# Weight subtractions on GpSimd cut into pieces of 256 columns, on one Trainium2 core

## The chip, the core and the metric

The kernel runs on one core of one Trainium2 chip. Five engines work side by side and meet only at semaphores: PE (TensorE, matrix products), DVE (VectorE), ACT (ScalarE), POOL (GpSimd) and SP (SyncE, which issues the DMAs here). The metric is device time in microseconds (us); lower is better. A profile of one execution shows when each instruction began and how long it took. "Span" is the time from the first to the last instruction of that execution.

## What is computed

One inference step of a two-layer encoder for 512 prompt tokens and 32 sample tokens, 544 columns in all, with a model width of 1024. Layer 0 mixes a short gated convolution with sparse attention, layer 1 is a recurrent block; both go on with cross-attention into 256 memory tokens and a gated feed-forward network of width 2816:

```
z = rmsnorm(x, g_mix) @ w_in
x = x + mixer(z) @ w_out            # layer 0: gated conv + sparse attention, layer 1: RG-LRU
x = x + mem_attn(rmsnorm(x, g_x), mem_k, mem_v, w_xq, w_xo)
val, g = split(rmsnorm(x, g_ffn) @ w_up)
x = x + (gelu(causal_conv(g)) * val) @ w_down
```

Nearly all the work is in the products with weights. All are float32.

## The kernel before

**Weights in chunks.** The weights are cut into 237 chunks of 128 rows of output, each 128 partitions by 1024 columns (eight blocks of 128 inputs), by 1408 for `w_down` (eleven blocks), or by 1280 where a small recurrent gate matrix rides behind. A product in float32 is built from three products of a rounded kind: with W = WHI + WLO and x = xh + xl it is WHI·xh + WHI·xl + WLO·xh. So each chunk passes through four stations, in two buffers (even and odd chunks):

1. SP loads it into `WRAW` (L399). It waits for `lo_done` of the chunk two before, since that frees the buffer.
2. ACT rounds it into `WHI` (L572). It waits for the load, and for PE to be through with the chunk two before (`chunk_done`).
3. POOL subtracts, `WLO = WRAW - WHI` (`lo`, L508), once ACT has counted `hi_done` up.
4. PE multiplies (L1087; L1296 to L1298 and L1305 to L1309 for the values of the memory tokens). It waits for `lo_done`.

A chunk of 1024 columns is 48 matmuls on PE (24 for one of the memory keys, 12 for one of the memory values).

**Halves.** In the chunks of `IN_HALVES` (the second part of the input projection, the memory values, the recurrent block's chunks and a few more) stations 2 to 4 work on two cuts, columns 0 to 512 and the rest, each with a count of its own. Elsewhere a chunk is one cut.

**The engines' orders** are written out by hand, each in its own block; an engine executes its instructions in that order. POOL does nothing but these subtractions, in chunk order, and in the two cross-attentions twelve other subtractions (`MKL`, `HL`, `QLOW`). DVE does the rest of the elementwise work: it adds results to the residual stream `X` (L1898, L1918), makes the low part `XL` (L1609, L1666) and sums squares `SQA` (L1614), computes the convolution taps of the feed-forward network `YB` (L2054, L2055), its gate `H` (L2058, L2059, L2062) and low part `HL` (L2064), and in the recurrent block the taps (L2123, L2125), the scan (L2150), the gating (L2159) and its low part (L2166). ACT's roundings of weights stand in its order between gelu, exponentials and square roots, and so can be late when one of these waits for DVE.

**Stages** in order of time, of the profiled execution: input projection with the indexer (0 to 174 us), memory values and attention (to 258), output projection (to 298), cross-attention (to 429), feed-forward network (to 826; its `w_up` chunks to 562, `w_down` to 628, then both again), recurrent block (to 987; in its last part chunks of the memory values are woven between chunks of its gate), and output projection, cross-attention and feed-forward network of layer 1.

Of the kernel before, what the change touches and what calls it, by code (L numbers as in the profile page):

```python
# [47 lines left out]
ALU = mybir.AluOpType  # L48
# [54 lines left out]
def parts(c, cols, halved=False):  # L103

    return [(1, 0, 512), (2, 512, cols)] if halved or c in IN_HALVES else [(2, 0, cols)]
# [59 lines left out]
def build(nc, a, o, scratch, bands):  # L165

    ctx = ExitStack()
    with ctx:
# [9 lines left out]
        def pack(start, limit, items):  # L178

            out = []  # L180
            for name, shape, dt in items:
                out.append(at(name, shape, dt, start))
                start += size(shape, dt)
            assert start <= limit, (items[0][0], start, limit)
            return out
# [16 lines left out]
        WRAW = pack(W_AT, C_AT, [("WRAW0", [P, CHUNK_MAX], F32), ("WRAW1", [P, CHUNK_MAX], F32)])  # L202
        WHI = pack(W_AT + 2 * CHUNK_MAX * 4, C_AT, [("WHI0", [P, CHUNK_MAX], F32R), ("WHI1", [P, CHUNK_MAX], F32R)])
        WLO = pack(W_AT + 4 * CHUNK_MAX * 4, C_AT, [("WLO0", [P, CHUNK_MAX], F32R), ("WLO1", [P, CHUNK_MAX], F32R)])
# [57 lines left out]
        WHIf = [w[:].bitcast(F32) for w in WHI]  # L262
# [24 lines left out]
        def query_high(tiles, u):  # L287

            return tiles[:, :, 2 * u + 1, 0:PROMPT]

        def value_split(tiles, pair):

            return tiles[:, 4 * pair:4 * pair + 4:2, 0:2 * MEM].rearrange("p u (k n) -> p u k n", k=2)

        def value_pair(pair):

            return MV[:, :, 512 * pair:512 * pair + 512].rearrange("p k (u n) -> p u k n", u=2)
# [17 lines left out]
        def sem(name):  # L315
            return ctx.enter_context(nc.semaphore(name))
# [3 lines left out]
        hi_done, lo_done, chunk_done, evicted = sem("hi_done"), sem("lo_done"), sem("chunk_done"), sem("evicted")  # L320
# [179 lines left out]

        @block.gpsimd
        def _(pool):
            def lo(c, cols, parity, halved=False):

                cuts = parts(None, cols, halved)
                for n, first, last in cuts:
                    pool.wait_ge(hi_done, c * 2 + n)
                    pool.tensor_tensor(WLO[parity][:, first:last], WRAW[parity][:, first:last], WHIf[parity][:, first:last],  # L508
                                       ALU.subtract).then_inc(lo_done, 2 // len(cuts))

            def keys_rest(l, pair):

                if pair == 0:
                    pool.wait_ge(keys_stored, 16 * l + 16)
                pool.wait_ge(key_high, 2 * l + pair + 1)
                pool.tensor_tensor(MKL[:, 4 * pair:4 * pair + 4, :], MK[:, 4 * pair:4 * pair + 4, :],
                                   MKHf[:, 4 * pair:4 * pair + 4, :], ALU.subtract).then_inc(key_low, 1)

            def values_rest(l, pair):
                pool.wait_ge(value_high, 2 * l + pair + 1)  # L520
                pool.tensor_tensor(value_split(HL, pair), value_pair(pair), value_split(HHf, pair),
                                   ALU.subtract).then_inc(value_low, 1)

            def queries_rest(l, u):
                pool.wait_ge(query_rounded, 4 * l + u + 1)
                pool.tensor_tensor(QLOW[:, 2 * u:2 * u + 2, 0:PROMPT], QX[:, 2 * u:2 * u + 2, 0:PROMPT], query_high(HHLf, u),
                                   ALU.subtract).then_inc(query_rest, 1)

            def cross(l):
                c0 = C0[f"xq{l}"]  # L530
                for m in range(8):
                    lo(c0 + m, COLS[c0 + m], (c0 + m) % 2)
                    if m in (2, 3):
                        keys_rest(l, m - 2)
                    if m in (3, 4):
                        values_rest(l, m - 3)
                    if m in (5, 7):
                        queries_rest(l, (m - 5) // 2)

            c = 0  # L540
            while c < N_CHUNKS:
                if c in (C0["xq0"], C0["xq1"]):
                    cross(int(c == C0["xq1"]))
                    c += 8
                    continue
                halved = c in IN_HALVES
                stop = min(x for x in (C0["xq0"], C0["odd"], C0["out_odd"], C0["xq1"], N_CHUNKS) if x > c)
                pair, n = COLS[c:c + 2], 0
                while c + 2 * n + 2 <= stop and COLS[c + 2 * n:c + 2 * n + 2] == pair and all(
                        (c + 2 * n + k in IN_HALVES) == halved for k in range(2)):  # L550
                    n += 1
                if n == 0:
                    lo(c, COLS[c], c % 2, halved)
                    c += 1
                    continue
                with pool.Fori(0, n) as i:
                    for k in range(2):
                        lo(i * 2 + (c + k), pair[k], (c + k) % 2, halved)
                c += 2 * n
            assert c == N_CHUNKS  # L560
# [1841 lines left out]
```

## Time and profile before

| | us |
|---|---|
| median of 3 runs | 1567.36 (1566.84 to 1568.86) |
| the profiled execution | 1569.01 |
| its span | 1567.2 |
| PE busy | 1551.7 (99%) |
| DVE busy | 988.1 (63%) |
| POOL busy | 668.7 (43%) |
| ACT busy | 641.3 (41%) |

A matmul's record is longer than the time until the next one can start, so a busy PE shows only its larger gaps. The granted clock of PE is full through the span but for one stretch of 3.4 us near 214 us. "Idle before" behind a row is the time that its engine did nothing ahead of it, with what ended that.

### The profile page before, as it was taken

To read this page: it belongs to the slowest core of one execution; us is meant where nothing else is said; L and a number is where in the kernel's file an instruction comes from. 1 tells how busy PE (TensorE), PEld (TensorE's weight loads), DVE (VectorE), ACT (ScalarE), POOL (GpSimd) and SP (SyncE) were. 2 spreads that over 40 slices of the span, in tenths; PEclk is the share of its full clock that TensorE was granted. 3 is DMA by queue.
4 is the path that set the end of the run, shared out by engine and by line. 5 is a ranking of instruction groups with operands and counts; after the bars stand their busy time and mean duration, and the time that the engine had idled before them with its cause. 6 is when DMAs were issued, how large, how long until landed. Compare 5 with 4: busy or idle time off the path is not lost.

```text
span 1567.2 us, 30879 instructions
## 1 busy us (share of the span) xinstructions
PE 1551.7 (99%) x11966; PEld 1490.0 (95%) x11966; DVE 988.1 (63%) x1408; ACT 641.3 (41%) x954; POOL 668.7 (43%) x318
## 2 busy tenths in 40 slices
PE   9999999999999999999999999999999999999999
PEld 7889848998999999999999998999899999999999
DVE  7798885776665564555657879757657552055530
ACT  6332464546443332333335675445543332133321
POOL 4345622471343433343435757554143334343442
PEclk9999999999999999999999999999999999999999
DMA  5343421340322232222223333334122223222222
GB/s 205 131 144 104 129 81 42 108 149 27 121 81 94 80 111 77 81 81 93 96 80 104 105 102 121 105 112 148 39 83 84 91 89 104 68 89 88 91 93 95
DMA packets 42393, 153.89 MB, mean 98 GB/s; under 512 B 5632, under 2 KB 6656, under 8 KB 41032
## 3 DMA queue, kind: packets, MB, share of 16 engines
q1 hardware_dynamic: 42312, 152.75, 29.2%
q8 instruction: 58, 0.95, 0.3%
q14 instruction: 23, 0.19, 0.0%
HBM read 145.53 MB, written 9.30 MB: 99 GB/s over the span
## 4 chain that ended last, share of the span: by engine, by line
PE 83%; DVE 7%; issue 4%; ACT 3%; POOL 2%; DMA 0%; POOLq 0%; SPq 0%; DVEq 0%; ACTq 0%
PE PS L1087 74%; PE AX L1087 3%; POOL WLO L508 2%; DVE TB L2123 1%; DVE SC L1726 1%; ACT PX L843 1%; PE AX L1475 1%; PE AX L1333 1%; PE PS L1365 1%; DVE RB L2125 1%; PE AX L1387 1%; DVE SC L1709 0%; DVE M L1708 0%; PE AX L1142 0%; PE AX L1255 0%
## 5 line engine op out<-in xcount | busy, mean ns | idle before, releaser
L508 POOL TENSOR_TENSOR WLO<-WRAW,WHI 128x1024 fp32r<-128x1024 f32 (+3 forms) x302 | 637.8, 2122 | 881.5 <-ACT WHI L572 881.3
L572 ACT ACTIVATE WHI<-WRAW 128x1024 fp32r<-128x1024 f32 (+3 forms) x302 | 268.8, 911 | 575.7 <-PE PS L1087 544.8
L1087 PE MATMUL PS<-XH,WHI 128*128 128x272 f32 (+1 forms) x2128 | 443.8, 290 | 1.4 <-DVE XL L1666 1.3
L1087 PE MATMUL PS<-XH,WLO 128*128 128x272 f32 (+1 forms) x2128 | 440.1, 288 | 0.0
L1087 PE MATMUL PS<-XL,WHI 128*128 128x272 f32 (+1 forms) x2128 | 437.7, 287 | 0.0
L1087 PEld LDWEIGHTS PS<-XH,WHI 128*128 128x128 f32 x2128 | 337.3, 188 | 8.6 <-issue 3.7
L1087 PEld LDWEIGHTS PS<-XL,WHI 128*128 128x128 f32 x2128 | 337.1, 188 | 0.0
L1087 PEld LDWEIGHTS PS<-XH,WLO 128*128 128x128 f32 x2128 | 335.3, 188 | 0.0
L1087 PE MATMUL PS<-HH,WHI 128*128 128x272 f32 x1216 | 252.5, 289 | 1.3 <-POOL WLO L508 1.2
L1087 PE MATMUL PS<-HL,WHI 128*128 128x272 f32 x1216 | 251.1, 288 | 0.0
L1087 PE MATMUL PS<-HH,WLO 128*128 128x272 f32 x1216 | 251.1, 288 | 0.0
L1087 PEld LDWEIGHTS PS<-HH,WHI 128*128 128x128 f32 x1216 | 190.2, 188 | 3.4 <-POOL WLO L508 2.6
L1087 PEld LDWEIGHTS PS<-HL,WHI 128*128 128x128 f32 x1216 | 190.0, 188 | 0.0
L1087 PEld LDWEIGHTS PS<-HH,WLO 128*128 128x128 f32 x1216 | 189.9, 188 | 0.0
L1898 DVE TENSOR_TENSOR X<-PS,X 128x544 f32 (+1 forms) x48 | 34.8, 724 | 154.1 <-PE PS L1087 154.1
L1609 DVE SCALAR_TENSOR_TENSOR XL<-X,PR,XH (+1 forms) x40 | 86.7, 2169 | 47.8 <-ACT XH L585 47.8
L2054 DVE SCALAR_TENSOR_TENSOR YB<-GB,PR,YB 128x548 f32<-128x548 f32 x44 | 72.3, 1643 | 52.5 <-ACT YB L911 52.5
L2064 DVE TENSOR_TENSOR HL<-H,HH 128x544 f32 (+1 forms) x44 | 76.8, 1745 | 40.1 <-ACT HH L920 40.1
L916 ACT ACTIVATE GE<-YB 128x548 f32<-128x548 f32 x44 | 29.1, 661 | 113.0 <-DVE YB L2055 113.0
L911 ACT ACTIVATE YB<-GB,PR 128x548 f32<-128x548 f32 x44 | 37.3, 847 | 37.6 <-DVE GB L2052 37.6
L1637 DVE TENSOR_TENSOR GB<-PS,RSTD 128x32 f32<-128x32 f32 x42 | 8.0, 192 | 67.3 <-PE PS L1087 67.3
L920 ACT ACTIVATE HH<-H 128x544 f32 (+1 forms) x44 | 29.0, 659 | 33.6 <-DVE H L2062 33.6
(328 smaller groups left out, 1854.2 us busy)
## 6 DMA issues: line engine op xcount, KB each, us to landing
WRAW<-in_w_in_even SPq DMA_DIRECT2D x29, 512.0 KB, 3.3
WRAW<-in_w_up0a SPq DMA_DIRECT2D x22, 512.0 KB, 3.2
WRAW<-in_w_up0b SPq DMA_DIRECT2D x22, 512.0 KB, 3.2
WRAW<-in_w_up1a SPq DMA_DIRECT2D x22, 512.0 KB, 3.2
WRAW<-in_w_up1b SPq DMA_DIRECT2D x22, 512.0 KB, 3.2
WRAW<-in_w_mv SPq DMA_DIRECT2D x16, 512.0 KB, 3.3
WRAW<-in_w_xq SPq DMA_DIRECT2D x16, 512.0 KB, 3.2
WRAW<-in_w_xo SPq DMA_DIRECT2D x16, 512.0 KB, 3.2
```

Source lines behind the costliest of these rows:

```text
L508: pool.tensor_tensor(WLO[parity][:, first:last], WRAW[parity][:, first:last], WHIf[parity][:, first:last], ALU.subtract).then_inc(lo_done, ...
L572: act.activation(WHI[parity][:, first:last], WRAW[parity][:, first:last], ACT.Copy).then_inc(hi_done, 2 // len(cuts))
L843: act.activation(px[0:nq, i, :], score_bank(s, i // 2)[0:nq, 256 * (i % 2):256 * (i % 2) + 256], ACT.Exp, scale=STAT[:, 1, i:i + 1] if XUN ...
L911: act.activation(YB[:], GB[:, 4:4 + TG], ACT.Identity, scale=par("f_w", f * 3 + (3 * q0 + 2)), bias=par("f_b", f + q0)).then_inc(gconv0, 1)
L916: act.activation(GE[:], YB[:], ACT.Gelu_apprx_tanh).then_inc(gelu_done, 1)
L920: act.activation(HH[:, f, :], H32[:], ACT.Copy).then_inc(hh_ready, 1)
L1087: ins = pe.matmul(dst, w, x, start=first, stop=last)
L1333: ins = pe.matmul(out, v, PTS[0:w, j % 2, n, kb, :, 0:nq], start=kb == 0, stop=kb == kbs - 1)
L1609: dve.scalar_tensor_tensor(XL[:, m, :], X[:, m, :], par(g, m + g0), XHf[:, m, :], ALU.mult, ALU.subtract).then_inc(xl_ready, 1)
L1898: dve.tensor_tensor(halves(X[:, m, :]), PS[:, (t0 + k) % 2, :, 0:H], halves(X[:, m, :]), ALU.add).then_inc(evicted, 1)
L2054: link(dve.scalar_tensor_tensor(YB[:], GB[:, 3:3 + TG], par("f_w", f * 3 + (3 * q0 + 1)), YB[:], ALU.mult, ALU.add))
L2064: dve.tensor_tensor(HL[:, f, :], H32[:], HHf[:, f, :], ALU.subtract).then_inc(hl_ready, 1)
```

## The change

Every call of `lo` writes its cut in pieces of at most 256 columns, one POOL instruction each. The semaphore `lo_done` is counted up by the last piece alone, by the same amount as before; the wait for `hi_done` stands once ahead of the cut. A chunk of 1024 columns becomes four instructions, a half of 512 two, a second half of 768 three, and a chunk of 1408 six (five of 256 and one of 128). Nothing else is changed; the twelve other subtractions of POOL stay whole.

```diff
-            def lo(c, cols, parity, halved=False):
+            def lo(c, cols, parity, halved=False, piece=256):
 
                 cuts = parts(None, cols, halved)
                 for n, first, last in cuts:
                     pool.wait_ge(hi_done, c * 2 + n)
-                    pool.tensor_tensor(WLO[parity][:, first:last], WRAW[parity][:, first:last], WHIf[parity][:, first:last],
-                                       ALU.subtract).then_inc(lo_done, 2 // len(cuts))
+                    for at_ in range(first, last, piece):
+                        w = slice(at_, min(at_ + piece, last))
+                        ins = pool.tensor_tensor(WLO[parity][:, w], WRAW[parity][:, w], WHIf[parity][:, w], ALU.subtract)
+                    ins.then_inc(lo_done, 2 // len(cuts))
```

POOL's order where the feed-forward network goes from `w_up` to `w_down`; _54 to _59 number the two buffers of each kind, and "x4" is so many like it in a row. This is a piece of the difference:

```order
-L508 TENSOR_TENSOR WLO_59<-WRAW_55,WHI_57 128x1408
+L510 TENSOR_TENSOR WLO_58<-WRAW_54,WHI_56 128x256 x4
+L558 REGISTER_ALU
+L558 COMPARE_AND_BRANCH
+L558 UNCONDITIONAL_BRANCH
+L558 ISA
+L510 TENSOR_TENSOR WLO_59<-WRAW_55,WHI_57 128x256 x5
+L510 TENSOR_TENSOR WLO_59<-WRAW_55,WHI_57 128x128
```

The last chunk of `w_up` now ends in four pieces, and the first chunk of `w_down` is six instructions where it was one; PE waits for the sixth.

POOL's order in the loop over the end of the recurrent block, gate and value chunks in halves, before:

```order
L508 TENSOR_TENSOR WLO_59<-WRAW_55,WHI_57 128x512
L507 REGISTER_ALU
L508 TENSOR_TENSOR WLO_59<-WRAW_55,WHI_57 128x512
L507 ISA
L508 TENSOR_TENSOR WLO_58<-WRAW_54,WHI_56 128x512
```

And now:

```order
L510 TENSOR_TENSOR WLO_59<-WRAW_55,WHI_57 128x256 x2
L507 REGISTER_ALU
L510 TENSOR_TENSOR WLO_59<-WRAW_55,WHI_57 128x256 x2
L507 ISA
L510 TENSOR_TENSOR WLO_58<-WRAW_54,WHI_56 128x256 x2
```

Each half is two instructions, with no wait between them. No other engine's order changes.

## Rows read from the trace of the kernel before

**Rows 1.** The page: busy us of each engine, and the chain that ended last.

```profile
PE 1551.7 (99%) x11966; PEld 1490.0 (95%) x11966; DVE 988.1 (63%) x1408; ACT 641.3 (41%) x954; POOL 668.7 (43%) x318
...
PE 83%; DVE 7%; issue 4%; ACT 3%; POOL 2%; DMA 0%; POOLq 0%; SPq 0%; DVEq 0%; ACTq 0%
```

**Rows 2.** Waits: who waited for whom, total us, times, longest.

```profile
PEld PS L1087 <- POOL WLO L508: 8.0, 13, 2.1
...
PE AX L1333 <- DVE MV L1794: 1.7, 1, 1.7
...
PE PS L1087 <- POOL WLO L508: 1.2, 2, 0.7
PE AX L1296 <- POOL WLO L508: 1.2, 2, 0.6
...
PE PS L1087 <- DVE MK L1768: 0.4, 1, 0.4
PE AX L1255 <- DVE IQ L1852: 0.4, 1, 0.4
```

**Rows 3.** Groups by form, DVE: names, shape, count | busy us, mean ns | idle before.

```profile
L2064 DVE TENSOR_TENSOR HL<-H,HH 128x544 f32 x40 | 73.9, 1847 | 37.2 <-ACT HH L920 37.2
...
L2064 DVE TENSOR_TENSOR HL<-H,HH 128x544 fp32r<-128x544 f32 x4 | 2.9, 725 | 2.9 <-ACT HH L920 2.9
```

**Rows 4.** Timeline of POOL, two halves in a row: start us, us, instruction.

```profile
180.43 2.54 POOL L508 TENSOR_TENSOR WLO<-WRAW,WHI 128x512 fp32r<-128x512 f32 x2 [2.67 <-ACT WHI L572]
```

**Rows 5.** Timelines of ACT and POOL, steady part of `w_up`.

```profile
700.38 1.06 ACT L572 ACTIVATE WHI<-WRAW 128x1024 fp32r<-128x1024 f32 x1 [0.20 <-PE PS L1087]
...
701.59 2.40 POOL L508 TENSOR_TENSOR WLO<-WRAW,WHI 128x1024 fp32r<-128x1024 f32 x1 [3.63 <-ACT WHI L572]
```

**Rows 6.** Timelines of POOL, DVE and PE, end of the recurrent block.

```profile
968.27 7.45 POOL L508 TENSOR_TENSOR WLO<-WRAW,WHI 128x512 fp32r<-128x512 f32 x4 [1.45 <-ACT WHI L572]
...
971.10 1.74 DVE L2159 TENSOR_TENSOR RB<-RG,RB 128x544 f32<-128x544 f32 x1
972.76 1.82 DVE L2166 TENSOR_TENSOR HL<-RB,HH 128x544 fp32r<-128x544 f32 x1
974.50 1.80 DVE L2159 TENSOR_TENSOR RB<-RG,RB 128x544 f32<-128x544 f32 x1
...
974.05 0.39 PE L1087 MATMUL PS<-XH,WHI 128*128 128x272 f32 x1
```

**Rows 7.** Timelines of POOL, DVE and PE, first chunk of `w_down`.

```profile
557.85 3.22 POOL L508 TENSOR_TENSOR WLO<-WRAW,WHI 128x1408 fp32r<-128x1408 f32 x1 [3.93 <-ACT WHI L572]
...
558.65 3.01 DVE L2054 SCALAR_TENSOR_TENSOR YB<-GB,PR,YB 128x548 f32<-128x548 f32 x1 [1.05 <-ACT YB L911]
...
563.32 0.19 DVE L2058 TENSOR_TENSOR H<-GE,RSTD 128x32 f32<-128x32 f32 x1 [0.73 <-ACT GE L916]
...
562.06 0.41 PE L1087 MATMUL PS<-HH,WHI 128*128 128x272 f32 x2
```

**Rows 8.** Timelines of POOL, DVE and PE, third chunk of `w_xo`.

```profile
390.04 2.41 POOL L508 TENSOR_TENSOR WLO<-WRAW,WHI 128x1024 fp32r<-128x1024 f32 x1 [20.01 <-ACT WHI L572]
...
390.87 2.16 DVE L1609 SCALAR_TENSOR_TENSOR XL<-X,PR,XH  x1 [1.25 <-ACT XH L585]
...
393.08 0.29 PE L1087 MATMUL PS<-HH,WHI 128*128 128x272 f32 x1
```

**Rows 9.** Attention: timelines of DVE and PE; busy us by engine, then PEclk.

```profile
206.82 2.58 DVE L1712 TENSOR_SCALAR MB<-SC 128x512 bf16<-128x512 f32 x1
...
213.24 0.65 PE L1333 MATMUL AX<-PTS,VT 128*64 128x512 f32 x2 [1.73 <-DVE MV L1794]
...
213.24:217.55 4.31, 4.31 (x14) 1.64 (x15) 3.21 (x14) 1.96 (x7) 1.35 (x1) 0.60 0.36 122
```

**Rows 10.** Output projection of layer 0: timeline of DVE; waits between 280 and 293 us.

```profile
276.31 2.21 DVE L1609 SCALAR_TENSOR_TENSOR XL<-X,PR,XH 128x544 fp32r<-128x544 f32 x1 [0.89 <-ACT XH L585]
...
ACT KST L646 <- DVE KRC L1782: 8.1, 2, 4.1
```

## Prediction, made before the changed kernel was run

> **What bounds the kernel.** I read the busy shares and the chain first, then PE's waits, then the timelines of POOL and DVE wherever PE takes up a new weight chunk with little to spare. PE is busy for 99% of the span and makes up 83% of the chain that ended last [rows 1]. So nothing that makes POOL or DVE faster is worth more than PE's idle time, 15.5 us (span less busy), of which part is the start and the end. What can be lost has no such bound: every place where POOL hands a chunk to PE just in time. The wait table shows that there are such places: PE's weight load waited for the subtraction 13 times, 8.0 us in all, PE itself four times, 2.4 us [rows 2].
>
> **What the subtraction shares with DVE.** The low part HL of 544 columns takes DVE 725 ns in one form and 1847 ns on average in the other [rows 3]. The long ones overlap a subtraction of POOL. At the end of the recurrent block the pattern is bare: four halves on POOL in a row take 7.45 us, and DVE's instructions, each with two inputs in SBUF, start at 971.10, 972.76 and 974.50, so 1.7 us apart [rows 6]. The two engines take turns, one instruction each. Two halves in a row that nothing disturbs take 2.54 us, 1.27 each [rows 4]. A whole `w_down` chunk takes 3.22 us [rows 7]; by the difference, 1.95 us for 896 columns, POOL holds the turn for 2.18 ns a column, 0.56 us for 256 columns and 1.12 for 512, and 0.14 us of each instruction is its own. A turn of DVE is then 1.74 less 1.12, 0.62 us.
>
> **The change, part by part.** *The pieces themselves.* Each added instruction costs POOL 0.14 us where nobody waits: 0.42 us on a chunk of 1024, 0.14 on a half, 0.70 on one of 1408. For most chunks it is hidden: in the steady part POOL's idle time began at 697.96 (701.59 less 3.63), and PE took that chunk up, and so freed the next buffer for ACT, near 700.2 [rows 5], 2.2 us later. Two things queue behind a late `lo_done`: PE, and on SP the load into the same buffer with all loads behind it.
>
> *The turns.* Where DVE has work waiting, each piece is now followed by a turn of DVE. DVE waits for 0.56 us at most in place of up to 3.07 us, and POOL gives up as many turns as there are gaps between pieces in which DVE has something to do. In the steady part of the feed-forward network that is at most two or three a chunk, 0.42 + 2 x 0.62 = 1.7 us against the 2.2 us of cover [rows 5]: hidden. It shows in four kinds of places.
>
> (1) First chunk of `w_down`, four times. POOL starts at 557.85 and ends at 561.07, PE takes the chunk at 562.06: 0.99 us to spare [rows 7]. In pieces: a to 558.41, b 558.55 to 559.11; YB, asked for at 558.65, has its turn to 559.73; c to 560.29; the next YB to 560.91; d to 561.47, e 561.61 to 562.17. The gate's first product, 0.73 us behind the gelu [rows 7], comes now near 561.8 and has its short turn; f from 562.3 to 562.6, and PE starts at 562.75 or so. That is 0.7 us late, and 1.3 if the gate's second product slips in ahead of f. I take 0.8 (the first order, with a share of the second), so 3.2 us; ends 0 and 5.2.
>
> (2) Third chunk of `w_xo`, twice. POOL 390.04 to 392.45, PE at 393.08 [rows 8]. XL waits from 390.87; with it and the sum of squares right behind it, two turns are given up before the last piece: 2.41 + 0.42 + 2 x 0.62 = 4.07, so 394.1, or 393.8 since a handed-over turn hides the 0.14. PE is 0.7 late: 1.5 us for both; ends 0 and 2.0.
>
> (3) The end of the recurrent block. Three halves stand in a row ahead of the PE start at 974.05 [rows 6], each with one turn of DVE, 1.74 us. With two pieces a half it is two turns as long as DVE has work, and the burst there has six instructions (scan, gating and low parts): 3 x 0.62 = 1.9 us. The same figure comes once more 13 us later, with one instruction less: 1.4. Together 3.3; lower end 3 x 2 x 0.14 = 0.8 if DVE's burst runs out, upper end 3.8. This is on the path: PE waits for POOL there already, 1.2 us [rows 2].
>
> (4) Some six places where the spare time is 0.05 to 0.3 us and no burst stands by (the second chunk of the program, the first of the index scores, three halves of the recurrent block): 0.1 us each, 0.5 in all, ends 0 and 1.
>
> *What is gained.* (5) In the attention the mask MB waits out a whole subtraction, 2.58 us [rows 9], and PE is idle for 1.73 us at 213.24 behind DVE; then its clock is granted at 0.60 over 4.3 us, that is 3.4 us at 1.2 GHz in place of 2.4 [rows 9]. With DVE 1.7 to 3 us earlier the exponentials and the memory values come earlier; what is late next is ACT's copy PTS, about 1.2 us ahead of now. Gain 1.2 us; another 1.1 if PE's shorter pause spares it the lower clock (half of 3.4 us would be 1.7, but not all of it is matmul-bound). I take 2.2, ends 0.5 and 2.8. (6) At 285 and 292 us PE waits for POOL, 1.2 us [rows 2], because ACT's rounding stood behind KST, which waited 8.1 us for KRC on DVE [rows 10], and KRC behind an XL of 2.21 us that waited for POOL [rows 10]. Here POOL takes longer, but starts over 2 us earlier: 1.2 gained, ends 0 and 1.2. (7) PE's waits for MK and IQ, 0.4 each [rows 2], and 0.2 of smaller ones: 1.0, ends 0.3 and 1.2.
>
> **The sum.** Lost 3.2 + 1.5 + 3.3 + 0.5 = 8.5 us, gained 2.2 + 1.2 + 1.0 = 4.4: 4.1 us longer. From the profiled execution, 1569.0 us, that gives 1573.1; it lies 1.65 above the median, so I predict 1571.5 for the median.
>
> **Rivals.** *No handover between queued pieces (chance 0.15).* If POOL's next piece keeps the turn, DVE gains nothing and POOL pays 0.14 a piece: (1) and (2) stay inside their spare time, (3) costs 0.8, (4) 0.5, gains none: +1.3 us, 1568.7. Against it: between the halves of [rows 6] DVE did get its turn each time. For it: those halves have a semaphore wait between them, the pieces have none.
> The Trainium skill's "GPSIMD Engine Reference" (2.1 Instruction dispatch) says that a core of GpSimd begins the next instruction as soon as its own share of the last is done; taken so, no gap is left for DVE. By that rule the sum is this rival's; no row of before shows two subtractions with nothing between them beside a waiting DVE.
>
> *The relief wins (0.08).* It decides at (1) and (3): if PE's late starts there stay under 0.3 us each, because a DVE instruction that comes later than I place it misses the turn, the losses are 1.2 + 0.5 + 1.5 + 0.5 = 3.7 and with gains of 5.2 the time is 1565.9; with (3) gone too, 1564.4. For it: the places of (1) depend on a few tenths of a us. Against it: 0.99 us less 0.70 leaves only 0.29 for the first turn.
>
> *Turns lost at half the places (0.17).* The handover is as I say, but the collisions cost 6 us in place of 8.5, or the gains reach 5.4 and the losses 7: 1569. Nothing decides against it but the timelines' tenths.
>
> *The change does nothing.* POOL's order shows the pieces; 0.01.
>
> **How the numbers follow.** My forecast has the rest, 0.59: 1570.5 to 1575. About 3.1 us, 0.2%, is what a measurement of this kernel can tell from no change. The range takes in the rivals at 1568.7 and 1569 and leaves out most of the relief: 1567 to 1575.8. Slower by over 0.2% is my forecast with little taken off, 0.57; within 0.2% the first and the third rival and a tail of the others, 0.37; faster by over 0.2% needs gains of over 5 us with losses under 2: 0.06.
>
> **What would show it.** Each step has its row after. POOL: pieces of about 0.7 us, of 1.2 where DVE is busy, and some 669 + 110 us busy. DVE: HL and YB near 1.3 us or less in the mean, busy down by 60 us or more. PE idle by POOL near 562, 760, 1297 and 1497 (0.7 each), near 393 and 1130 (0.7 each), and in the recurrent block's end up to 2 us each in two places. No pause over 0.6 us near 213, no clock of 1.2 GHz there, none at 285 and 292. I am wrong if DVE's instructions are still as long (no handover), if POOL's pieces take 0.9 us or more where DVE is idle (then every chunk is late, and the loss is tens of us), or if the four places of (1) show no idle.

## The result, and the profile after

| | us, median | lowest to highest | runs |
|---|---|---|---|
| before | 1567.97 | 1566.84 to 1568.86 | 6 |
| after | 1578.56 | 1576.08 to 1581.22 | 6 |
| predicted | 1571.5 | range 1567.0 to 1575.8 | |

The changed kernel is slower: ratio 1.007, 95% interval 1.006 to 1.008. The sign was forecast, the size was not: 10.6 us in place of 4.1, and outside the range. The six executions of the changed kernel also lie 5 us apart, those of before 2 us. The profiled execution of the changed kernel is the shortest of its six, 1576.08 us with a span of 1574.3.

The page after, busy us of each engine and the chain (compare [rows 1]):

```profile
PE 1549.6 (98%) x11964; PEld 1488.5 (95%) x11966; DVE 866.5 (55%) x1408; ACT 643.3 (41%) x954; POOL 872.8 (55%) x1036
...
issue 33%; PE 31%; POOL 31%; DVE 3%; ACT 1%; POOLq 1%; DMA 0%; SPq 0%; DVEq 0%; ACTq 0%
```

DVE is busy for 122 us less and POOL for 204 us more. (The prediction said some 110; what is above that is turns given up, which lie inside POOL's records.) PE's own work is the same (1549.6 against 1551.7 us of records), and the span is 7.1 us longer: nearly all that DVE won was time that nobody waited for. POOL has gone from 2% of the chain to 31%, and "issue", time in which the engine waited for nothing that the profile shows, from 4% to 33%; these are shares of one chain of work and not what a step costs.

Waits after, PE's on POOL and the largest new one on DVE (compare [rows 2]; columns as there):

```profile
PE PS L1089 <- POOL WLO L510: 6.8, 12, 1.3
...
PE AX L1298 <- POOL WLO L510: 3.7, 4, 1.3
...
PE AX L1165 <- DVE SQA L1648: 2.2, 1, 2.2
...
PE AX L1089 <- POOL WLO L510: 0.9, 1, 0.9
```

PE waited for POOL 2.4 us before and 11.4 now (6.8 + 3.7 + 0.9). The row with SQA is new and does not name POOL at all; it becomes the main thing below.

Groups by form, DVE's low part HL after (compare [rows 3]):

```profile
L2066 DVE TENSOR_TENSOR HL<-H,HH 128x544 f32 x40 | 30.9, 773 | 37.6 <-ACT HH L922 37.6
```

1847 ns have become 773. POOL's pieces by form:

```profile
L510 POOL TENSOR_TENSOR WLO<-WRAW,WHI 128x256 fp32r<-128x256 f32 x988 | 830.6, 872 | 682.4 <-ACT WHI L574 682.4
```

A piece takes 872 ns in the mean. The timelines of POOL and PE at the start of the program:

```profile
12.96 8.88 POOL L510 TENSOR_TENSOR WLO<-WRAW,WHI 128x256 fp32r<-128x256 f32 x8 [4.24 <-ACT WHI L574]
...
21.99 0.49 PE L1089 MATMUL AX<-XH,WHI 128*128 128x272 f32 x2 [0.87 <-POOL WLO L510]
```

Eight pieces beside DVE's sums of squares take 8.88 us, 1.1 each, so POOL gave DVE a turn in nearly every gap. PE takes chunk 2 at 21.99, 0.87 us late; before, that chunk had 1.4 us to spare.

The first chunk of `w_down` and the third of `w_xo` (compare [rows 7, 8]), POOL, DVE and PE:

```profile
558.69 4.91 POOL L510 TENSOR_TENSOR WLO<-WRAW,WHI 128x256 fp32r<-128x256 f32 x6 [3.02 <-ACT WHI L574]
...
559.55 1.16 DVE L2056 SCALAR_TENSOR_TENSOR YB<-GB,PR,YB 128x548 f32<-128x548 f32 x1 [1.05 <-ACT YB L913]
...
562.63 0.60 DVE L2060 TENSOR_TENSOR H<-GE,RSTD 128x32 f32<-128x32 f32 x1 [0.73 <-ACT GE L918]
...
563.65 0.52 PE L1089 MATMUL PS<-HH,WHI 128*128 128x272 f32 x2 [0.53 <-POOL WLO L510]
...
389.95 3.79 POOL L510 TENSOR_TENSOR WLO<-WRAW,WHI 128x256 fp32r<-128x256 f32 x4 [19.66 <-ACT WHI L574]
...
390.84 1.13 DVE L1611 SCALAR_TENSOR_TENSOR XL<-X,PR,XH  x1 [1.25 <-ACT XH L587]
...
393.88 0.51 PE L1089 MATMUL PS<-HH,WHI 128*128 128x272 f32 x2 [0.64 <-POOL WLO L510]
```

The prediction let the six pieces end 4.75 us behind their start (557.85 to 562.6) and PE begin 4.9 behind it; they took 4.91, and PE began 4.96 behind (563.65). It put the four at 3.8 (390.04 to 393.8); they took 3.79.

The end of the recurrent block (compare [rows 6]), POOL, DVE and PE:

```profile
969.57 9.43 POOL L510 TENSOR_TENSOR WLO<-WRAW,WHI 128x256 fp32r<-128x256 f32 x8 [1.52 <-ACT WHI L574]
...
970.63 1.29 DVE L2152 TENSOR_TENSOR_SCAN RB<-RA,RB 128x544 f32<-128x544 f32 x1
971.84 1.19 DVE L2161 TENSOR_TENSOR RB<-RG,RB 128x544 f32<-128x544 f32 x1
972.94 1.26 DVE L2168 TENSOR_TENSOR HL<-RB,HH 128x544 fp32r<-128x544 f32 x1
...
962.49 0.52 PE L1089 MATMUL PS<-XH,WHI 128*128 128x272 f32 x2 [1.30 <-POOL WLO L510]
...
972.49 0.50 PE L1298 MATMUL AX<-WHI,MH 128*128 128x512 f32 x1 [0.96 <-POOL WLO L510]
974.84 0.50 PE L1298 MATMUL AX<-WHI,MH 128*128 128x512 f32 x1 [0.70 <-POOL WLO L510]
977.18 0.52 PE L1089 MATMUL PS<-XH,WHI 128*128 128x272 f32 x2 [0.68 <-POOL WLO L510]
```

Four halves take 9.43 us where they took 7.45. DVE's starts are 1.1 to 1.2 us apart, 1.7 before: one turn for each 256 columns. PE is late at 962 too, which the prediction did not list.

**The new wait.** The scaled query QX of the first cross-attention, timelines of DVE, POOL and PE after:

```profile
320.29 7.11 DVE L1936 SCALAR_TENSOR_TENSOR QX<-QX,PR,SQA 128x544 f32<-128x544 f32 x2
...
318.13 2.83 POOL L510 TENSOR_TENSOR WLO<-WRAW,WHI 128x256 fp32r<-128x256 f32 x4
320.91 2.43 POOL L523 TENSOR_TENSOR HL<-MV,HH 128x1024 fp32r<-128x1024 f32 x1
323.29 2.83 POOL L510 TENSOR_TENSOR WLO<-WRAW,WHI 128x256 fp32r<-128x256 f32 x4
...
329.99 1.18 PE L1165 MATMUL AX<-SQA,CST 128*128 128x272 f32 x4 [2.16 <-DVE SQA L1648]
```

The same line's twelve instructions together, with min, median and max ns:

```profile
L1936 DVE SCALAR_TENSOR_TENSOR QX<-QX,PR,SQA x12: 774/784/6410, 320.3 to 1094.0; 128x544 f32<-128x544 f32 x12
```

The first QX takes 6.41 us where it takes 0.78 undisturbed. It starts at 320.29, in the last of four pieces, and ends at 326.70, 0.6 us behind the last of the next four (326.1): five POOL instructions in a row began in that time and none let it in. Nor are they stretched, as those that give a turn are: 2.43 us for the whole HL, 0.7 for each piece. DVE had lost its turn until POOL ran out of work. PE then waited 2.16 us.

### The profile page after: what moved, and what is told of

Same layout as the page of the kernel before. It is cut to its first block, busy times and chain, and to the rows that moved or that the text cites. A ratio compares the mean times of both kernels' runs of the same rounds, so it can differ in the third digit from the quotient of the medians.

```text
span 1574.3 us, 31423 instructions
## 1 busy us (share of the span) xinstructions
PE 1549.6 (98%) x11964; PEld 1488.5 (95%) x11966; DVE 866.5 (55%) x1408; ACT 643.3 (41%) x954; POOL 872.8 (55%) x1036
## 4 chain that ended last, share of the span: by engine, by line
issue 33%; PE 31%; POOL 31%; DVE 3%; ACT 1%; POOLq 1%; DMA 0%; SPq 0%; DVEq 0%; ACTq 0%
POOL WLO L510 30%; PE PS L1089 26%; PE AX L1089 1%; PE AX L1389 1%; PE PS L1367 1%; PE AX L1335 1%; PE AX L1307 1%; PE AX L1308 0%; POOLq L558 0%; PE AX L1311 0%; DVE QX L1936 0%; DMA X<-in_x 0%; PE AX L1257 0%; ACT WHI L574 0%; DVE KRC L1784 0%
## 5 line engine op out<-in xcount | busy, mean ns | idle before, releaser
L510 POOL TENSOR_TENSOR WLO<-WRAW,WHI 128x256 fp32r<-128x256 f32 x1020 | 844.0, 859 | 682.4 <-ACT WHI L574 682.4
L2056 DVE SCALAR_TENSOR_TENSOR YB<-GB,PR,YB 128x548 f32<-128x548 f32 x44 | 45.2, 1026 | 52.7 <-ACT YB L913 52.7
L1611 DVE SCALAR_TENSOR_TENSOR XL<-X,PR,XH (+1 forms) x40 | 46.2, 1154 | 48.0 <-ACT XH L587 48.0
L2066 DVE TENSOR_TENSOR HL<-H,HH 128x544 f32 (+1 forms) x44 | 33.8, 769 | 40.6 <-ACT HH L922 40.6
L1616 DVE TENSOR_TENSOR SQA<-SQA,SQ 128x544 f32<-128x544 f32 x40 | 49.2, 1229 | 0.0
```

The costliest lines, as they stand in the source:

```text
L510: ins = pool.tensor_tensor(WLO[parity][:, w], WRAW[parity][:, w], WHIf[parity][:, w], ALU.subtract)
L1611: dve.scalar_tensor_tensor(XL[:, m, :], X[:, m, :], par(g, m + g0), XHf[:, m, :], ALU.mult, ALU.subtract).then_inc(xl_ready, 1)
L1616: dve.tensor_tensor(SQA[:], SQA[:], SQ[:, k, :], ALU.add).then_inc(sq_summed, 1)
L2056: link(dve.scalar_tensor_tensor(YB[:], GB[:, 3:3 + TG], par("f_w", f * 3 + (3 * q0 + 1)), YB[:], ALU.mult, ALU.add))
L2066: dve.tensor_tensor(HL[:, f, :], H32[:], HHf[:, f, :], ALU.subtract).then_inc(hl_ready, 1)
```

## The experiments

Where each chunk's subtraction is cut or whole is set by one function, and in the diffs below only that line differs from kernel to kernel:

```diff
+            width = lambda c: 2048 if 144 <= c <= 153 else 256
...
-                        lo(i * 2 + (c + k), pair[k], (c + k) % 2, halved)
+                        lo(i * 2 + (c + k), pair[k], (c + k) % 2, halved, width(c + k))
```

The numbers 2048, 512, 256 and 128 are the largest width of a piece; 2048 leaves a cut whole. The loops over pairs of chunks are split where the width changes. This one is `end_whole`. All theories agree that the pieces are to blame; they differ in where and how: **T1**, turns given up, each place by itself, as the prediction has it; **T2**, something that follows the pieces and is not a turn at the place itself: the lost turn of QX, and the clock.

### The changed kernel again

> The changed kernel once more, unaltered. Two things are open after its first trace: DVE's scaled query QX at 320 us lasted 6.41 us, across five POOL instructions, and the median of the executions lies 2.5 us above the profiled one, those with a mean granted clock of 0.998 or 0.999 being the long ones. If the lost turn at 320 us is a matter of tenths, it is gone here or elsewhere; if it follows from the order, it is there again at the same place. If the scatter comes from the clock, executions of clock 1.0 take 1576 to 1577.5, those below take 1579 to 1581, and a trace of the second kind shows some 3 us of 0.5 to 0.7 granted clock behind a pause of PE.

Median 1578.1 (1574.79 to 1584.15, 6 runs), ratio 1.0061 (1.0049 to 1.0073). The profiled execution is the longest of them, 1584.15 us, and it has the lost turn twice. Its timelines of DVE (QX in both cross-attentions) and PE:

```profile
320.84 7.11 DVE L1936 SCALAR_TENSOR_TENSOR QX<-QX,PR,SQA 128x544 f32<-128x544 f32 x2
...
1068.25 7.13 DVE L1936 SCALAR_TENSOR_TENSOR QX<-QX,PR,SQA 128x544 f32<-128x544 f32 x2
...
330.54 0.72 PE L1165 MATMUL AX<-SQA,CST 128*128 128x272 f32 x2 [2.16 <-DVE SQA L1648]
```

A window behind that pause; the first of the last three numbers is the granted clock:

```profile
330.54:340.05 9.51, 9.51 (x60) 9.20 (x61) 6.32 (x5) 2.42 (x4) 5.13 (x5) 0.82 0.94 333
```

The granted clock is 0.82 over the 9.5 us behind PE's pause of 2.16 us: 3.4 us of them at 1.2 GHz, the rest at 2.4. In the first trace of the changed kernel the pause was as long and the clock behind it stayed at 1.00:

```profile
329.99:339.50 9.51, 9.51 (x74) 9.35 (x75) 6.43 (x6) 3.99 (x6) 6.22 (x7) 1.00 0.95 331
```

By the starts of PE's chunks on both sides, against the kernel before, the lost turn cost 2.4 us in the first trace and 4.0 at each of the two places here, where the lower clock came with it. Both are a matter of the execution; the kernel is the same. The two executions lie 8.1 us apart, and 5.6 of it is this (two times 4.0 less 2.4); the rest is spread over the start, the feed-forward network and 1.1 us at the recurrent block's chunk 144.

### The recurrent block's end whole

> As the changed kernel, but the chunks 144 to 153 (the end of the recurrent block and the first of the output projection behind it) are subtracted whole. If turns given up to DVE are what makes PE late there, PE's six pauses behind POOL between 962 and 992 us (5.7 us together in the trace of the changed kernel) shrink to the 1.3 us of before, and the time falls by 4 to 5 us, to 1573.5 to 1574.5. If the lateness comes from ACT and DVE, which are late themselves by then, less than 2 us come back. If the pauses also bring the lower clock in some executions, the scatter of the times shrinks with them, and the median falls by 6 or more.

Median 1572.17 (1568.42 to 1577.26, 12 runs), ratio 1.0026 (1.0015 to 1.0038). 6 us come back, a little over what was expected of T1. Twelve executions show what the scatter is made of: four at 1568.4 to 1568.8, five at 1571.9 to 1573.7, three at 1575.3 to 1577.3. The profiled one, 1573.68, is of the middle group and has one lost turn, at 321.17 and not at 1061.87 (timeline of DVE):

```profile
321.17 7.10 DVE L1936 SCALAR_TENSOR_TENSOR QX<-QX,PR,SQA 128x544 f32<-128x544 f32 x2
...
1061.87 4.12 DVE L1936 SCALAR_TENSOR_TENSOR QX<-QX,PR,SQA 128x544 f32<-128x544 f32 x2
```

And the window behind it, with the clock at 0.82 once more:

```profile
330.86:340.37 9.51, 9.51 (x60) 9.35 (x61) 6.34 (x5) 2.47 (x4) 5.14 (x5) 0.82 0.97 333
```

None, one and two lost turns fit the three groups, 3.5 us apart; only the middle one was traced, so this reading of the groups is argued and not shown.

### Eight single chunks whole

> As the changed kernel, but eight single chunks are subtracted whole: 2 (PE late by 1.1 us at 21.99), 11 (0.4 at 84.57), 55 and 171 (third of w_xo, 1.0 each), and 83, 113, 199 and 229 (first of w_down, 0.7 each). If each is late by its own pieces alone, the losses there go: 1.1 + 0.4 + 2.0 + 2.8 = 6.3 us less, 1572. If a whole subtraction only moves the wait (DVE's burst beside it then takes longer, and PE waits for DVE or for the next chunk), 2 to 4 us less, 1575. DVE instructions beside these eight are as long again as before.

Median 1573.84 (1569.3 to 1574.49, 5 runs), ratio 1.0034 (1.0021 to 1.0047); expected of T1 1572. 4.3 to 4.7 us less than the changed kernel by the medians, and its trace has no lost turn. Against the first trace of the changed kernel PE wins 1.2 us at chunk 2, 0.8 at each third `w_xo` chunk and 2.8 over the two feed-forward networks, where the first `w_down` chunks lie, 5.7 in all. Chunk 11, from which 0.4 was expected, gave nothing: PE is late there by 0.3 us with it whole too. Of what is won, not all arrives: the two spans lie 6.8 us apart, 2.4 of them the lost turn of the first trace, so 4.4 are left. The gains near 213 us and between chunks 121 and 144 came out 0.4 and 0.7 smaller here. What lost turns add to the medians of either kernel comes on top.

### Pieces where DVE's relief helps alone

> Pieces of 256 columns only in the chunks 12 to 42 (indexer, memory values, attention, first part of the output projection) and 121 to 143 (keys, convolution and first gates of the recurrent block), all others whole. By the comparison of the two traces the gains lie there: 0.5 us at 109, 3.1 near 213, 0.4 at 292, 2.0 between 830 and 922, and hardly a loss. If gains and losses are each their own place's, the time is that of the kernel before less 5 to 6 us: 1562 to 1563.5. If what is gained early is given back where the next chunk waits for its load or for ACT's rounding, it is 1565 to 1568.

```diff
+            width = lambda c: 256 if 12 <= c <= 42 or 121 <= c <= 143 else 2048
```

Median 1562.42 (1561.84 to 1562.47, 5 runs), ratio 0.9964 (0.9951 to 0.9977): 5.3 us faster than before, as expected if each place stands by itself, and the steadiest of all. This version beats both kernels. Its page:

```profile
PE 1547.0 (99%) x11964; PEld 1489.0 (95%) x11966; DVE 968.6 (62%) x1408; ACT 642.6 (41%) x954; POOL 702.1 (45%) x439
```

DVE is relieved of 20 us here, of 122 in the changed kernel. A sixth of the relief brings all the gain.

### The query projections whole

> As the changed kernel, but the sixteen chunks of the two query projections (45 to 52 and 161 to 168) are subtracted whole. In four traces of kernels with pieces there, DVE's first scaled query QX lasted 6.4 us four times in eight, and each time it had started 0.06 to 0.08 us behind the start of a piece that had followed another one without a gap; where POOL's instructions were whole it never did. If pieces there are what lets DVE lose its turn for good, no instruction of DVE lasts over 4 us now, no clock below full stands behind 330 or 1070 us, and the executions lie within 1.5 us of each other at 1574 to 1576, where those of the changed kernel spread over 8 us up to 1584. If the scatter has another source (the load queue, the recurrent block's pauses), it stays at 5 us or more.

Median 1575.08 (1573.85 to 1576.83, 5 runs), ratio 1.0049 (1.0035 to 1.0063). 3.0 to 3.5 us come back from chunks at which PE did not wait for POOL. QX in the timeline of DVE:

```profile
320.19 3.56 DVE L1936 SCALAR_TENSOR_TENSOR QX<-QX,PR,SQA 128x544 f32<-128x544 f32 x2
```

Two instructions in 3.56 us, none lost, and no clock below full. The scatter is 3 us, twice what was expected and a third of that of the changed kernel; something smaller is left of it.

### Pieces in the query projections only

> The other way round: pieces of 256 columns in these sixteen chunks only, all others whole. By the theory of the lost turn the executions fall into groups: without one at 1567 to 1568.5, with one 3 to 4 us later (a pause of PE of 2.2 to 2.4 us, and what the lower clock behind it costs), with two 6 to 8 us later. If the lost turn needs a start that only the pieces further ahead bring about, all executions lie at 1567 to 1569, as before.

Median 1567.49 (1566.59 to 1572.02, 11 runs), ratio 1.0002 (0.9993 to 1.0011). Eight executions at 1566.6 to 1568.0, three at 1570.4, 1570.5 and 1572.0. The trace is of the first kind and has no lost turn (QX takes at most 2.95 us). The three look like the second group of the theory, but none was traced, and executions of before at 1569.7 to 1571.0 occur too (4 of 27 in the last series). The pieces alone do not bring the lost turn about as often as in the changed kernel: in the traces of kernels with pieces in chunks 49 and 165 it came in 4 of 8 places where other chunks were cut too, and in none of 2 here.

### Pieces of 512

> Pieces of 512 columns in all chunks: the halves are whole as before, a chunk of 1024 is two instructions, one of 1408 three. If a late start costs one turn for each added gap between pieces: the recurrent block's end costs nothing (5.0 us back), a first w_down chunk takes 3.22 + 0.28 + one or two turns of 0.62, 4.1 to 4.7, against 4.2 of room, so 0 to 0.5 late in place of 0.7, and the third w_xo chunk 2.41 + 0.14 + 0.62, 3.2 against 3.0 of room. Together 1568 to 1571 without a lost turn at 320 or 1070 us, up to 7 more with two. Of the gains near 213 and 285 us most should stay, since DVE waits 1.1 us at most there. If the cost lies in POOL's pieces as such (the fixed 0.14 us), the time is 1567 to 1568.

Median 1568.37 (1567.34 to 1569.36, 11 runs), ratio 1.0005 (0.9996 to 1.0014). In the lower part of the expected 1568 to 1571, and only 0.4 us above the range of the rival (the cost of POOL's pieces as such, 1567 to 1568), so the time does not part the two; the trace does: nothing is lost in the recurrent block, PE is 0.4 to 0.5 us late at the first `w_down` chunks, and of the gains one of the two waits near 288 us goes. The gain expected near 213 us did not come (PE's pause there is 1.23 us). Gains and losses cancel to what can't be told from before. QX took at most 3.1 us.

### The recurrent block's end in pieces of 128

> Whole subtractions but for the chunks 144 to 153, and these in pieces of 128 columns: the same place with twice as many gaps as in the changed kernel. With pieces of 256 this place cost 5.0 us (the step from end_whole to the changed kernel). If every gap gives up a turn, a half of 512 columns takes 4 x (0.28 + 0.62) = 3.6 us in place of 2.4 and the place costs 12 us or more: 1580. If the number of turns is bound by what DVE has in hand (about six instructions a burst, all served by the pieces of 256 already), only the fixed 0.14 us of six more pieces comes to each of three places: 5 + 2.5, 1575.

Median 1578.39 (1577.35 to 1580.02, 5 runs), ratio 1.007 (1.0056 to 1.0084): 10.7 us for this place alone, nearer to the upper theory. POOL, DVE and PE:

```profile
970.95 10.54 POOL L510 TENSOR_TENSOR WLO<-WRAW,WHI 128x128 fp32r<-128x128 f32 x16 [1.15 <-ACT WHI L574]
...
973.35 0.91 DVE L2161 TENSOR_TENSOR RB<-RG,RB 128x544 f32<-128x544 f32 x1
974.18 0.97 DVE L2168 TENSOR_TENSOR HL<-RB,HH 128x544 fp32r<-128x544 f32 x1
975.08 0.98 DVE L2161 TENSOR_TENSOR RB<-RG,RB 128x544 f32<-128x544 f32 x1
...
974.63 0.51 PE L1298 MATMUL AX<-WHI,MH 128*128 128x512 f32 x1 [1.72 <-POOL WLO L510]
978.22 0.50 PE L1298 MATMUL AX<-WHI,MH 128*128 128x512 f32 x1 [1.92 <-POOL WLO L510]
```

DVE's starts are now 0.8 to 0.9 us apart: one turn for each 128 columns. The half that PE waits for at 974.63 went from 970.95 to about 974.6, 3.6 us, as the first theory says; the number of turns is bound by DVE's work only in the halves behind. Pieces twice as fine cost this place twice as much: between the starts of chunks 144 and 154 PE loses 11.3 us against the kernel before, where the changed kernel's first trace loses 4.9. About 1.0 of the 11.3 is the lower clock: the granted clock is 0.91 over 970 to 990 us, 3.4 us at 1.2 GHz behind the pause of 1.92 us.

### The kernel before again

> The kernel before, unaltered, for a second trace. The trace that the prediction was read from has a pause of PE of 1.73 us at 213 us and half clock behind it. In two other kernels whose instructions are those of before up to that point the pause was 0.98 and 1.01 us and the clock stayed full. If the pause and the low clock were that one execution's, this trace has about 1.0 us and full clock there, reaches the output projection 2.1 to 2.7 us earlier, and the time is 1566.7 to 1567.7. If they belong to the kernel, they are here again.

Median 1567.31 (1566.37 to 1568.16, 10 runs), ratio 0.9998 (0.9988 to 1.0007). PE's timeline near 213 us:

```profile
212.22 1.08 PE L1333 MATMUL AX<-PTS,VT 128*64 128x512 f32 x4 [0.98 <-DVE MV L1794]
```

The window that answers to the one in [rows 9]:

```profile
213.24:217.55 4.31, 3.62 (x21) 1.66 (x20) 4.13 (x16) 3.13 (x11) 0.28 (x1) 1.00 0.37 122
```

A pause of 0.98 us and full clock, and the trace ends 1.7 us earlier than the first one. The pause of 1.73 us and the 3.4 us at 1.2 GHz were that one execution's. Where it came from stands in the timelines of DVE and POOL of this second trace:

```profile
206.69 0.43 DVE L1712 TENSOR_SCALAR MB<-SC 128x512 bf16<-128x512 f32 x1
...
206.99 2.41 POOL L508 TENSOR_TENSOR WLO<-WRAW,WHI 128x1024 fp32r<-128x1024 f32 x1 [1.87 <-ACT WHI L572]
```

Here the mask MB begins 0.30 us ahead of POOL's subtraction and takes 0.43 us. In the first trace that subtraction began at 206.72, 0.10 us ahead of MB, and MB waited it out, 2.58 us [rows 9].

### The first chunks of w_down alone in pieces

> Pieces of 256 columns in the first chunk of each w_down (83, 113, 199, 229) alone, all others whole: step (1) of the prediction by itself. The prediction's working says PE is 0.7 to 0.8 us late at each, 3.2 in all; the traces of the changed kernel and of late_whole show 0.63 to 0.79 at each. So 2.6 to 3.0 us above the kernel before, 1570.2 to 1570.7, and a wait of PE for POOL of 0.53 at each of the four places. If the lateness there needs the pieces of the chunks ahead as well, under 1 us.

```diff
+            width = lambda c: 256 if c in (83, 113, 199, 229) else 2048
```

Median 1570.09 (1569.35 to 1572.09, 11 runs), ratio 1.0019 (1.001 to 1.0028): 2.8 us, 0.7 for each of the four.

```profile
561.32 0.52 PE L1089 MATMUL PS<-HH,WHI 128*128 128x272 f32 x2 [0.53 <-POOL WLO L510]
```

PE's timeline has the wait of 0.53 us here and, of 0.52 or 0.53, at 760, 1300 and 1499 us: the pieces of these chunks are enough for it, without those of the chunks ahead.

### The early relief alone

> Pieces in the chunks 12 to 42 alone. Against cross_only, whose subtractions are whole there, the trace of relief_only gained 0.4 us at 110, 0.8 at 213, and 0.9 and 0.5 at 285 and 292: 2.6 us, and another 2.0 in the recurrent block's chunks 121 to 143. If the two parts add up, this is 1565 to 1565.4, and relief_only's 1562.4 needs both. If the time follows the first trace's 3.1 us at 213, it is 1563.5 or less.

Median 1564.77 (1564.29 to 1566.05, 11 runs), ratio 0.9983 (0.9974 to 0.9992): 2.5 us from the chunks 12 to 42, as expected. Another 2.4 to 2.8 us are left for relief_only's chunks 121 to 143 (2.4 between the two medians, 2.8 of its 5.3 against before); its trace gains 2.3 between the chunks 121 and 154. That the parts add up fits all three, but the second part alone was not run.

### One query chunk of each layer whole

> As the changed kernel, but of the sixteen query chunks only 49 and 165 are whole, the ones whose last pieces the scaled query QX runs into when it starts. If the turn is lost by a start within tens of nanoseconds of a piece's start, QX starts beside a whole subtraction or the whole HL behind it, waits 3 us at most, and no instruction of DVE lasts 6 us: 1574 to 1576.5, as cross_whole. If five POOL instructions in a row are what keeps DVE out, wherever it starts, the 6 us wait is there in about half of the places still and the time is 1577 to 1579.

```diff
+            width = lambda c: 2048 if c in (49, 165) else 256
```

Median 1574.14 (1573.9 to 1575.85, 5 runs), ratio 1.0049 (1.0035 to 1.0062). Two chunks of 237 give 4.0 to 4.4 us back. DVE and POOL:

```profile
319.94 3.71 DVE L1936 SCALAR_TENSOR_TENSOR QX<-QX,PR,SQA 128x544 f32<-128x544 f32 x2
...
317.78 2.40 POOL L510 TENSOR_TENSOR WLO<-WRAW,WHI 128x1024 fp32r<-128x1024 f32 x1
320.14 2.93 POOL L523 TENSOR_TENSOR HL<-MV,HH 128x1024 fp32r<-128x1024 f32 x1
323.01 3.82 POOL L510 TENSOR_TENSOR WLO<-WRAW,WHI 128x256 fp32r<-128x256 f32 x4
```

QX starts in the whole subtraction, gets its turn at the boundary at 320.14, and HL is stretched from 2.4 to 2.93 us by it: turns as usual, though POOL's instructions behind are the same, and likewise in layer 1 (QX takes 0.80 us at 1062.87). The five executions lie within 2 us. So what loses the turn lies in the start beside the pieces of chunk 49, not in the row of five. In the five traces with pieces there QX started 0.06 to 0.08 us behind a piece's start in the four places where the turn was lost, and 0.07 to 0.10 us in the six where it was not. It is a matter of some ten nanoseconds, and the start alone does not separate the cases cleanly; what decides it stays open.

## Why the prediction was wrong, step by step

Where PE takes up some of the chunks, in the second trace of before and in the first of the changed kernel (us; each is the start of the chunk's first matmul), and how far the second is behind:

| chunk | before | after | behind | what lies between |
|---|---|---|---|---|
| 1 | 15.04 | 14.83 | -0.21 | start |
| 3 | 28.10 | 29.01 | 0.91 | chunk 2 |
| 12 | 90.09 | 91.26 | 1.17 | index scores |
| 28 | 173.69 | 174.37 | 0.68 | IQ |
| 40 | 262.91 | 262.78 | -0.13 | attention |
| 45 | 296.28 | 295.77 | -0.51 | waits behind KST |
| 51 | 337.91 | 339.83 | 1.92 | lost turn of QX |
| 56 | 397.14 | 399.98 | 2.84 | third `w_xo` chunk |
| 121 | 824.80 | 828.63 | 3.83 | two first `w_down` chunks |
| 144 | 947.47 | 949.11 | 1.64 | keys, convolution, first gates |
| 154 | 991.35 | 997.86 | 6.51 | end of the recurrent block |
| 172 | 1134.33 | 1141.65 | 7.32 | third `w_xo` chunk |
| end | 1565.5 | 1574.3 | 8.8 | two first `w_down` chunks |

**The step that failed** is the rule behind every turn of the sum, that a DVE instruction which waits gets its turn at the next gap between POOL's instructions. At QX it did not, and PE's wait for the first cross-attention's query, a wait on DVE and not on POOL, stands in no term: 3.0 to 4.4 us of the 10.6. The other misses are sizes, the largest in (3), (5) and (7), and they partly cancel.

| step | predicted | measured |
|---|---|---|
| (1) first `w_down` chunks | +3.2 | +2.8 (in first_down, where these chunks alone are cut) |
| (2) third `w_xo` chunks | +1.5 | +1.7 (0.9 and 0.8) |
| (3) end of the recurrent block | +3.3 | +4.9 (4.7 to 5.5 in four other traces) |
| (4) small places | +0.5 | +1.4 |
| (5) attention | -2.2 | -0.8 |
| (6) waits at 285 and 292 us | -1.2 | -0.4 |
| (7) MK, IQ, small | -1.0 | -2.7 (of it -2.2 between chunks 121 and 144; -1.5 to -1.8 there in six other traces) |
| a lost turn | none | +2.4 in this trace; 3 to 4.4 of the median |

**The mechanism held everywhere but at QX**: the engines alternate, one instruction each, though no semaphore stands between the two; 2.18 ns a column, 0.14 us for an instruction and 0.62 us for a turn gave the six pieces of `w_down` and the four of `w_xo` to within 0.2 us. (1) and (2) stand. The rival without a handover is ruled out by the rows at 12.96 and 969.57 us; it looks that way at one place only, at QX. None of the prediction's three signs of being wrong came: it was wrong by a wait that no sign watched. By the rule of the Trainium skill's "GPSIMD Engine Reference" (2.1 Instruction dispatch), taken as the prediction took it, no gap would have been left and the eight pieces at 12.96 would have taken 0.7 us each; the trace does not agree there (1.1 each).

**(3) was short by 1.6 us** since it had two places and there are three. The two came out at 1.7 to 1.8 each (1.9 and 1.4 were said); the third is the gate chunk 147, for which PE waits 1.30 us at 962.49. In the profile of before PE took up that half right behind its subtraction without an idle record, and the prediction filed such halves under "small places, no burst stands by", though DVE's scan and gating stand by there just as in [rows 6]. Only half of the 1.3 us is given up inside that half itself, whose subtraction took 2.40 us in place of 1.77. The other 0.7 comes by a path that the prediction named and priced at nothing, the load behind a late `lo_done`. ACT's rounding of the chunk, after and before:

```profile
959.32 1.16 ACT L574 ACTIVATE WHI<-WRAW 128x512 fp32r<-128x512 f32 x2 [3.21 <-DMA WRAW<-in_w_odd]
...
958.50 1.16 ACT L572 ACTIVATE WHI<-WRAW 128x512 fp32r<-128x512 f32 x2 [1.21 <-PE PS L1087]
```

It waits for its load now and waited for PE before, with PE equally far in both traces (to 0.02 us at chunk 146). The load waits for `lo_done` of chunk 145, which came at 954.96 in place of 953.78. At the last of the three places 0.8 of the 1.7 us come the same way (the rounding at 984.35 waits 4.49 us for its load; before, at 980.44, it waited for PE).

**(4) was short by 0.9 us**: chunk 2 had 1.4 us to spare and was passed over for that, but the eight sums of squares beside it take a turn from every piece, 4.74 us where the whole took 2.40.

**(5) was an accident read as a habit.** The pause of 1.73 us and the half clock of [rows 9] were in none of the later traces with whole subtractions there (0.98 to 1.01 us in four, 1.23 in pieces_512, full clock in all), and in those four the mask did not wait out a subtraction either (0.43 us). What the step built on hung on MB beginning 0.10 us too late. It counted the going of all this as a gain of the change; and the same accident had already been taken off once, by the 1.65 us with which the sum went from the profiled execution to the median. What is left is 0.8 us; what is late next is indeed ACT's copy PTS, as the step said. **(6)** was too large by two thirds: the earlier start of chunk 43 is eaten by its own four pieces (PE still waits 0.62 at 283), and only 44 gains. relief_only, with 43 and 44 whole, takes both waits. **(7)** was too small: of the 2.2 us between the chunks 121 and 144 the profile of before named 0.4 (MK) as a wait of PE on DVE; the rest was spread over waits too short to be listed, or is that trace's: six others with pieces there gain 1.5 to 1.8.

**The lost turn was in no step.** Its share is the difference of the changed kernel's medians, 1578.56 and 1578.1, to those with its place disarmed, 1575.08 and 1574.14: 3.0 to 4.4 us, and most of the scatter. With it the steps add up, within what one trace and the medians differ by: (1) to (7) as measured give 2.8 + 1.7 + 4.9 + 1.4 - 0.8 - 0.4 - 2.7 = 6.9, from 1567.4 that is 1574.3, where chunk_49_whole has 1574.14; and the lost turns bring it to 1578. Without them the prediction would have been 3 us short and inside its range, but by luck: (3) and (4) missed 2.5 us of loss and (5) and (6) counted 2.2 us of gain too much, 4.7 together, and (7) and (1), off by 1.7 and 0.4 the other way, made good nearly half of it. The Trainium skill's "SBUF — State Buffer" (SBUF: two separate sides) says that a DVE instruction with two SBUF inputs and a GpSimd instruction that reads SBUF contend for a shared pair of ports, which whoever starts first has for its whole instruction while the other blocks. The trace agrees in the recurrent block's end, where DVE's starts are 1.1 to 1.2 us apart, one for each piece; at QX the wait went over five instructions.

## What to carry to other kernels

Cutting one engine's instructions finer where two engines alternate moves time from the one to the other, here a turn of 0.6 us for each cut; it pays only where the path goes through the engine that is relieved. Look at each of the places where the cut engine hands over just in time, including those where the bound engine shows no idle record and those with a microsecond to spare beside a burst, and follow what queues behind a late hand-over (here the next load into the same buffer). Cut only elsewhere: 54 chunks of 237 gave -5.3 us, all of them +10.6. Before a rare pause in a trace is counted as something to win, take a second trace of the same kernel.

## What the runs showed of the hardware that was not expected

DVE can lose its turn against GpSimd over several instructions in a row: 6.4 us over five of them, until GpSimd had no more (four of the ten places where QX met a string of pieces of 256). Everywhere else in the two traces of the changed kernel a DVE instruction with two inputs in SBUF waited out one further GpSimd instruction at most, and that only where it had begun within 0.08 us of that instruction's start. Which of two instructions begins first can hang on 0.1 us and differ from execution to execution: MB took 0.43 us ahead of a subtraction and 2.58 behind its start. A subtraction of 128 columns takes 0.46 us by itself and 0.9 with a turn of DVE, one of 256 0.74 and 1.2. A pause of TensorE of 2.16 us left the clock at 2.4 GHz in one execution and was followed by 3.4 us at 1.2 GHz in another of the same kernel.
